# Both feed-forwards of the first block through Strassen's seven products in both matmuls, and the conditioning row products moved

**Profile.** One profiled execution on the slowest core, in us unless ns is written; L12 is line 12 of the kernel. 1 busy time (PEld: TensorE's weight loads), 2 busy tenths in 40 slices (PEclk: granted clock), 3 DMA queues, 4 the chain that ended last, 5 costly groups with the idle time before them and its releaser, 6 DMA issues.

```text
span 1868.6 us, 23771 instructions
## 1 busy us (share of the span) xinstructions
PE 1820.7 (97%) x8690; PEld 926.1 (50%) x8691; DVE 732.7 (39%) x1501; ACT 244.4 (13%) x506; POOL 207.3 (11%) x399
## 2 busy tenths in 40 slices
PE   9999999999999999999999999999999999999997
PEld 4466878744667777565433333333333333333332
DVE  4554453445536763297522122212222212222222
ACT  1411101114110000232101010101000101000101
POOL 0200000002006868422000000000000000000000
PEclk9999999999999999999999999999999999999999
DMA  8142443341448874316799999999999699999995
GB/s 323 68 180 98 180 181 136 113 193 68 180 191 319 325 287 185 130 46 268 284 424 427 428 429 428 429 429 428 429 429 428 252 425 428 429 427 429 428 427 240
DMA packets 41184, 558.13 MB, mean 299 GB/s; under 512 B 4599, under 2 KB 5495, under 8 KB 6557
## 3 DMA queue, kind: packets, MB, share of 16 engines
q1 hardware_dynamic: 40396, 556.06, 72.0%
q10 hardware_dynamic: 720, 1.18, 0.2%
HBM read 556.16 MB, written 1.06 MB: 298 GB/s over the span
## 4 chain that ended last, share of the span: by engine, by line
PE 68%; DMA 22%; DVE 7%; ACT 1%; issue 1%; DVEq 0%; SPq 0%; ACTq 0%; POOLq 0%
DMA mega<-in_exp_w 17%; PE PS L2270 12%; PE PS L1955 9%; PE PS L1977 8%; PE PS L2310 8%; PE PS L1639 7%; PE PS L1904 7%; DMA tenth<-in_exp_w 5%; PE PS L1816 3%; PE PS L2256 2%; PE PS L2154 1%; PE PS L2000 1%; PE PS L1994 1%; PE PS L2263 1%; PE PS L1610 1%
## 5 line engine op out<-in xcount | busy, mean ns | idle before, releaser
L2270 PE MATMUL PS<-mega,tb 128*64 128x512 f32 x1728 | 378.2, 593 | 9.0 <-POOLq L2434 8.2
L2270 PEld LDWEIGHTS PS<-mega,tb 128*64 128x64 f32 x1728 | 123.5, 137 | 258.3 <-issue 239.9
L1526 DVE TENSOR_SCALAR tmp<-PS 128x512 f32<-128x512 f32 x34 | 23.5, 692 | 557.1 <-PE PS L2270 557.1
L2310 PE MATMUL PS<-mega,tb 128*64 128x512 f32 x896 | 198.4, 595 | 0.0
L1639 PE MATMUL PS<-mega,hT 128*128 128x512 f32 (+2 forms) x416 | 171.1, 551 | 0.0
L1955 PE MATMUL PS<-hT,mega 128*128 128x256 f32 x736 | 161.0, 379 | 0.0
L1977 PE MATMUL PS<-mega,late 128*128 128x512 f32 x352 | 154.7, 593 | 0.0
L1955 PEld LDWEIGHTS PS<-hT,mega 128*128 128x128 f32 x736 | 139.5, 190 | 22.6 <-issue 4.3
L2310 PEld LDWEIGHTS PS<-mega,tb 128*64 128x64 f32 x896 | 61.9, 137 | 133.1 <-issue 128.0
L1639 PEld LDWEIGHTS PS<-mega,hT 128*128 128x128 f32 x416 | 74.6, 190 | 59.1 <-issue 47.0
L1977 PEld LDWEIGHTS PS<-mega,late 128*128 128x128 f32 x352 | 65.8, 190 | 75.8 <-issue 75.6
(11 more groups left out here) (496 smaller groups left out, 2026.9 us busy)
## 6 DMA issues: line engine op xcount, KB each, us to landing
mega<-in_exp_w SPq DMA_DIRECT2D x154, 2048.0 KB, 26.4
mega<-in_w_gate_up SPq DMA_DIRECT2D x22, 2048.0 KB, 9.0
tenth<-in_exp_w SPq DMA_DIRECT2D x19, 2048.0 KB, 29.3
late<-in_exp_w SPq DMA_DIRECT2D x19, 2048.0 KB, 28.4
mega<-in_ada_w SPq DMA_DIRECT2D x12, 2048.0 KB, 9.6
mega<-in_w_down SPq DMA_DIRECT2D x10, 2048.0 KB, 7.3
mega<-in_w_in_part SPq DMA_DIRECT2D x9, 2048.0 KB, 10.0
mega<-in_w_out SPq DMA_DIRECT2D x6, 2048.0 KB, 8.5
```

Of the source, the lines that this page charges most:

```text
L1526: ch.to(v.tensor_scalar(mgs, PS[:, 0, :], SWIGLU_LIMIT, None, ALU.min), g.m_gs, n + 1)
L2270: ins = pe.matmul(PS[64 * h:64 * h + 64, b, :], xg[:, o:o + 64], slot_of(r, s)[:, w:w + 512], start=False, stop=k == KC - 1, skip_group_ch ...
L2310: ins = pe.matmul(PS[64 * h:64 * h + 64, 2, :], aT[:, P * (c % 4) + 64 * (c // 4):P * (c % 4) + 64 * (c // 4) + 64], slot_of(r, s)[:, o:o ...
```

**Timings so far.**

| what | value |
|---|---|
| median of three | 1871.41 us (1870.27 to 1871.77) |
| the profiled execution | 1870.68 us, span 1868.6 us |
| TensorE matmul busy | 1820.7 us, 97% |
| VectorE busy | 732.7 us, 39% |
| ScalarE busy | 244.4 us, 13% |
| GpSimd busy | 207.3 us, 11% |
| DMA | 558.13 MB, mean 299 GB/s |
| first layer's feed-forward | from about 168 to 384 us of the span |
| second layer's feed-forward | from about 541 to 777 us |
| experts | from about 928 us to the end |

**Reference program.**

```python
for l in range(2):                                   # first block
    x = x + mix @ w_out[l]                           # attention mixers
    h = rms_norm(x, ffn_norm[l])
    gate, up = jnp.split(h @ w_gate_up[l], 2, -1)    # 1024 -> 2 x 2816
    x = x + (jax.nn.silu(gate) * up) @ w_down[l]     # 2816 -> 1024
mod = jax.nn.silu(c) @ ada_w + ada_b                 # second block, 1024 -> 6 x 1024
sh1, sc1, g1, sh2, sc2, g2 = jnp.split(mod, 6, -1)
hn = rmsnorm(h, mix_pre_g) * (1 + sc1) + sh1         # GLA and S5 mixers follow
h = h + g1 * rmsnorm(mix, mix_post_g)
hn2 = rmsnorm(h, ffn_pre_g) * (1 + sc2) + sh2        # top 4 of 32 experts follow
h = h + g2 * rmsnorm(moe_ffn(hn2), ffn_post_g)
```

**Modification.** Both layers now take blocks 1 to 10 of the gate and up product and all of the down product through seven products on quarters. The down product no longer alternates with the gate and up blocks: all 11 activations are kept, and the six down slots run after the last block, with seven PSUM banks adding up over all slots and VectorE combining them at the end. The products of neighbouring gate and up blocks alternate between two sets of three banks. The first two of the four weight sums are made by GpSimd in the first layer and by VectorE in the second. The conditioning moves to the first layer's feed-forward: `ada_w` comes transposed, and each of 48 chunks is one VectorE multiply and reduce against `silu(c)`, which is read from PSUM in blocks 1 to 10 and from SBUF afterwards; TensorE takes no part in it. The gate rows go out to memory and come back broadcast, and GpSimd multiplies them by the gains. The order of the loads and their slots change with this.

```diff
-FAST_LAYERS = 1
 FIRST, SIXTH, FIFTH, SEVENTH, THIRD, SECOND, FOURTH = range(1, 8)
-MODS = 6
+HALVES, MODS = 12, 6
+CHUNKS = (0, 4, 3, 4, 4, 3, 4, 3, 4, 3, 2, 3, 3, 3, 3, 2, 0)
+DN_SLOTS = (FF_BLOCKS + 1) // 2
+DOWN_ORDER = [(0, which) for which in (FIRST, SECOND, FOURTH, SIXTH, FIFTH, THIRD, SEVENTH)]
+for _j in range(1, DN_SLOTS - 2):
+    DOWN_ORDER += [(_j, which) for which in (FIRST, SECOND, SIXTH, FIFTH, FOURTH, THIRD, SEVENTH)]
+DOWN_ORDER += [(DN_SLOTS - 2, which) for which in (FIRST, SECOND, SIXTH, FIFTH, THIRD)]
+DOWN_ORDER += [(DN_SLOTS - 1, which) for which in (FIRST, SIXTH, SECOND, FIFTH, THIRD)]
+DOWN_ORDER += [(_j, which) for which in (SEVENTH, FOURTH) for _j in (DN_SLOTS - 2, DN_SLOTS - 1)]
+DOWN_BANK = {FIRST: 6, SECOND: 3, THIRD: 4, SIXTH: 5, FIFTH: 0, FOURTH: 1, SEVENTH: 2}
...
-            def modulated(m):
-                for i in range(2):
-                    n = 2 * m + i
-                    slot, use = PLACE[("ada", n), 1]
+            def chunk(n):
+                (h, c), m = divmod(n, 4), n // 8
+                slot, use = PLACE[("ada", h), 0]
+                if c == 0:
                     v.wait_ge(landed[slot], 16 * use + 16)
-                    if i == 0 and m >= 1:
-                        v.wait_ge(g.d_ps, m)
-                    wt = ring[:, slot, :].rearrange("p (k n) -> p k n", k=KC)
-                    link(v.tensor_scalar(macc[i], wt[:, 0, :], cs[:, 0:1], None, ALU.mult))
-                    for k in range(1, KC - 1):
-                        link(v.scalar_tensor_tensor(macc[i], wt[:, k, :], cs[:, k:k + 1], macc[i], ALU.mult, ALU.add))
-                    ins = v.scalar_tensor_tensor(macc[i], wt[:, KC - 1, :], cs[:, KC - 1:KC], macc[i], ALU.mult, ALU.add)
-                    link.to(ins, g.d_acc, n + 1)
+                at = 16 * (m // 3) + 8 * (m % 3) + n % 8
+                to = gate_columns[:, 8 * (m // 3) + n % 8:8 * (m // 3) + n % 8 + 1] if m % 3 == 2 else mc[:, at:at + 1]
+                wt = ring[:, slot, 1024 * c:1024 * c + 1024]
+                if n < sum(CHUNKS[:FF_BLOCKS]):
+                    halves_of = [t.rearrange("p (b n) -> p b n", b=2) for t in (c_junk, wt)]
+                    link(v.tensor_tensor_reduce(halves_of[0], PS[:, 6:8, :], halves_of[1], 0.5, 0.0, ALU.mult, ALU.add, to))
+                else:
+                    link(v.tensor_tensor_reduce(c_junk, c_row, wt, 0.5, 0.0, ALU.mult, ALU.add, to))
+                if c == 3:
                     v.sem_inc(freed[slot], 1)
...
+                def quarter_sums(quarter, total, n, which, there):
+                    ((b11, b12), (b21, b22)), (s1, s2, s4) = quarter, total
+                    there()
                     if 1 in which:
-                        slot, use = PLACE[("gu", i), l]
-                        v.wait_ge(landed[slot], 16 * use + 16)
-                        link.to(v.tensor_tensor(wsum1, b12, b11, ALU.subtract), g.t_w, n + 1)
-                        link.to(v.tensor_tensor(wsum2, b22, wsum1, ALU.subtract), g.t_w, n + 2)
+                        link.to(v.tensor_tensor(s1, b12, b11, ALU.subtract), g.t_w, n + 1)
+                    if 2 in which:
+                        link.to(v.tensor_tensor(s2, b22, s1, ALU.subtract), g.t_w, n + 2)
                     if 3 in which:
-                        link.to(v.tensor_tensor(b12, b22, b12, ALU.subtract), g.t_w, n + 3)
-                        link.to(v.tensor_tensor(wsum4, b21, wsum2, ALU.subtract), g.t_w, n + 4)
+                        v.wait_ge(g.t_w, n + 1)
+                        link.to(v.tensor_tensor(b12, b22, b12, ALU.subtract), g.t_x, n + 1)
+                    if 4 in which:
+                        v.wait_ge(g.t_w, n + 2)
+                        link.to(v.tensor_tensor(s4, b21, s2, ALU.subtract), g.t_x, n + 2)
+
+                def next_sums(i, which):
+                    if l == 0 and which[0] < 3:
+                        which = which[2:]
+                    if not which:
...
+                def act_sums(j):
+                    n = 4 * (DN_SLOTS * l + j)
+                    a11, a12, a21, a22 = (act_tiles(j, l, t, h) for t in range(TT) for h in range(2))
+                    s1, s2, s3, s4 = (act_sum(j, i) for i in range(4))
+                    link.to(v.tensor_tensor(s1, a21, a22, ALU.add), g.s_s, n + 1)
+                    link.to(v.tensor_tensor(s2, s1, a11, ALU.subtract), g.s_s, n + 2)
+                    link.to(v.tensor_tensor(s4, a12, s2, ALU.subtract), g.s_s, n + 3)
+                    link.to(v.tensor_tensor(s3, a11, a21, ALU.subtract), g.s_s, n + 4)
+
+                def condition(b, first, last):
+                    if l == 0:
+                        for n in range(sum(CHUNKS[:b]) + first, sum(CHUNKS[:b]) + min(last, CHUNKS[b])):
+                            chunk(n)
+
+                def first_block():
...
                 def fast_block(i):
-                    n = l * (FF_BLOCKS - 1) + i - 1
+                    n, q = fast_before(l, i), 3 * (i % 2)
                     us0, us1 = us_T[:, 0:256], us_T[:, 256:512]
+                    condition(i, 0, 1)
                     v.wait_ge(g.e_e, 3 * n + 2)
                     link(v.tensor_tensor(p16, e1, e6, ALU.add))
+                    condition(i, 1, 2)
+                    if l == DEPTH - 1:
+                        v.wait_ge(g.p_p, 7 * n + FIFTH)
+                    next_sums(i, (1,))
                     v.wait_ge(g.p_p, 7 * n + SEVENTH)
-                    link.to(v.tensor_tensor(p167, PS[:, 6, 0:256], e1, ALU.add), g.s_v, n + 1)
+                    link.to(v.tensor_tensor(p167, PS[:, q + 2, 0:256], e1, ALU.add), g.s_v, n + 1)
...
+                    condition(i, 2, 3)
                     v.wait_ge(g.p_p, 7 * n + THIRD)
-                    link(v.tensor_tensor(us0, PS[:, 5, 0:256], p16, ALU.add))
+                    link(v.tensor_tensor(us0, PS[:, q + 1, 0:256], p16, ALU.add))
+                    condition(i, 3, 4)
+                    next_sums(i, (3,))
                     v.wait_ge(g.s_th, l * (2 * FF_BLOCKS - 1) + 2 * i)
-                    link(v.scalar_tensor_tensor(th_T[:, 0:256], th_T[:, 0:256], 1.0, PS[:, 4, 0:256], ALU.add, ALU.mult))
+                    link(v.scalar_tensor_tensor(th_T[:, 0:256], th_T[:, 0:256], 1.0, PS[:, q, 0:256], ALU.add, ALU.mult))
                     v.wait_ge(g.p_p, 7 * n + FOURTH)
...
-                    if i >= 2:
-                        v.wait_ge(g.s_dn, l * FF_BLOCKS + i - 1)
-                    link.to(v.scalar_tensor_tensor(act_T[i % 2], th_T, 0.5, us_T, ALU.mult, ALU.mult), g.s_actv, l * FF_BLOCKS + i + 1)
-                    if i + 1 < FF_BLOCKS:
-                        weight_sums(i + 1, (1, 3))
...
+                def down_slot(j):
+                    if j >= 1:
+                        v.wait_ge(g.p_v, slot_done(l, j - 1))
+                    act_sums(j + 1)
+                    condition(FF_BLOCKS + j, 0, 1)
+                    v.wait_ge(g.p_v, down_done(l, j, FIFTH))
+                    down_sums(j + 1, (1, 2))
+                    if j + 1 == DN_SLOTS - 1:
+                        down_sums(j + 1, (3, 4))
+                    condition(FF_BLOCKS + j, 1, 2)
+                    if j + 1 < DN_SLOTS - 1:
+                        down_sums(j + 1, (3,))
+                        v.wait_ge(g.p_v, down_done(l, j, FOURTH))
+                        down_sums(j + 1, (4,))
+                    condition(FF_BLOCKS + j, 2, 3)
+
+                def summed_up(done, between):
+                    r1, r2 = th_T, us_T
+                    (x00, x01), (x10, x11) = ([x[:, t, 512 * nh:512 * nh + 512] for nh in range(2)] for t in range(TT))
+
+                    def product(which):
+                        v.wait_ge(g.p_v, down_done(l, DN_SLOTS - 1, which))
+                        return PS[:, DOWN_BANK[which], :]
+
+                    v.wait_ge(g.s_re, 2 * l + 2)
+                    link(v.tensor_tensor(x00, x00, r1, ALU.add))
+                    link(v.tensor_tensor(r1, r1, product(SIXTH), ALU.add))
+                    link(v.tensor_tensor(x00, x00, product(SECOND), ALU.add))
+                    link(v.tensor_tensor(r2, r1, product(FIFTH), ALU.add))
+                    link(v.tensor_tensor(x01, x01, r2, ALU.add))
+                    done(0, v.tensor_tensor(x01, x01, product(THIRD), ALU.add))
+                    link(v.tensor_tensor(x11, x11, product(FIFTH), ALU.add))
+                    between()
+                    link(v.tensor_tensor(r1, r1, product(SEVENTH), ALU.add))
+                    link(v.tensor_tensor(x10, x10, r1, ALU.add))
+                    link(v.tensor_tensor(x11, x11, r1, ALU.add))
+                    done(1, v.tensor_tensor(x10, x10, product(FOURTH), ALU.add))
+
+                first_block()
+                for i in range(1, FF_BLOCKS):
...
+                def down_product(j, which):
+                    m, n = sums_of(l, FF_BLOCKS - 1 + j), 4 * (DN_SLOTS * l + j)
+                    if which == FIRST:
+                        if (("dn", j), l) in PLACE:
```

(188 more changed lines are left out.)

414 lines of the change are left out of this document (189 added, 225 removed).

**Estimate beforehand.** TensorE was taken to bound the feed-forwards where the change acts. Savings of 13.0, 18.9 and 10.1 us made 42.0 us, against 2 to 5 us of waits; forecast 1833 us, range 1826 to 1845 us.

**Outcome.** The kernel now needs 1.2% less time.

The changed kernel takes 1851.74 us (median of four, 1844.4 to 1853.14) against 1871.59 us on the same chip: a ratio of 0.9883, with a 95% interval of 0.9871 to 0.9895. It is faster by 19.9 us, less than half of the 42.0 us in the prediction's sum, and outside the predicted range.

A forecast was written before the change was run, and what follows sets the result against it.

The forecast's parts named there:

- the prediction's sum: TensorE's path loses 13.0 us in second-layer gate and up blocks, 18.9 us in down products, 10.1 us in conditioning: 42.0 us.
- 2 to 5 us of waits in all: Waits expected in the first layer, at each feed-forward's start and at the turn to down: 2 to 5 us together.
- the places that the prediction named: First layer's VectorE load, each feed-forward's start, and the turn from gate and up to down; 2 to 5 us together.
- an unlikely way to a slower kernel: First-layer VectorE and GpSimd slow each other, blocks take 16.5 us, further losses follow: about 1877 us; chance of slower 0.04.
- VectorE just keeps up: First-layer blocks: VectorE needs about 10 us plus handshakes per block, against TensorE's 12.5 us.

**Why the prediction was too low.**

**The forecast of a faster kernel, and what is removed, were right.** The kernel became 19.9 us faster; the prediction had 42.0 us leave TensorE's path, most of them in the gate and up and the down products, and 1833 us as the time. The down product takes 66.15 us a layer instead of 75.6 us, and ten gate and up blocks of 12.51 us take 125.06 us where nothing stalls them, in the first layer with four conditioning chunks moved to later blocks. Experts and DMA passed the earlier start on in full: 20.3 us of lead when the mixers' output product starts, 20.3 us at the end.

**The step that failed is "2 to 5 us of waits in all".** Waits and the slow stretches behind them took 21.7 us in the profiled execution: 10.6 us in the second layer, 4.9 us at the first layer's start and 6.2 us at the entry to the second block's mixers. Of the places that the prediction named for its 2 to 5 us, the first layer showed a loss; the turn from gate and up to down showed none in either layer.

**The main cause of the shortfall is a burst of VectorE work in a block that had become short.** The eight VectorE operations that build the S5 output matrices stand behind block 4 of the second layer, in one piece; before, they stood in one piece behind block 7 and cost TensorE nothing. A block with its down chunk was 20.7 us of TensorE; now a block is 12.5 us, and VectorE was already busy for 44.36 of the 50 us ahead of the burst. The burst took 11 us, TensorE stood idle for 8.4 us, and the next products ran at half clock. With the same operations spread one per block, the kernel took 1840.49 us, 31.7 us faster than before instead of 19.9 us, and the layer's ten blocks 127.0 us instead of 136.2 us. The prediction had priced VectorE in the first layer only, and left the second layer's output matrices out.

**GpSimd beside VectorE doubled that burst.** An operation of 0.69 us took up to 2.72 us while GpSimd made its tables. With GpSimd held until the burst was over, the burst took 5.3 us and TensorE's waits in that layer fell from 8.4 to 2.3 us, yet the kernel's time of 1849.09 us is not clear of the 1851.74 us without the hold: the deferred tables slowed VectorE afterwards, and the mixers took 92.2 us instead of 86.1 us. The prediction had named this mutual slowing for the first layer, but only as an unlikely way to a slower kernel, and gave it nothing in its sum.

**"VectorE just keeps up" in the first layer was right on average and wrong at the start.** From 209 us on TensorE had no gap there, with VectorE busy for 94.80 of 104 us: 11.4 us per block of 12.5 us, where the prediction had estimated about 10 us. The chunks took their estimated 1225 ns; sums with both inputs in SBUF were stretched beside GpSimd (a mean of 1060 ns where 424 ns was the shortest). But VectorE entered the blocks late: block 0's own work kept it until 188.8 us, while TensorE began block 1 at about 183.7 us, and seven of the chunks stood in the first two blocks. With four of these moved to later blocks the kernel took 1845.6 us, 6.7 us more gain by the medians and 3.9 us by the end of the second layer's feed-forward in the traces. With both this and the spread burst it took 1836.65 us, 37.0 us faster than before: 17 of the 22 missing microseconds came back, some 12 us of them in the two feed-forwards and 2 us behind them by the traces (the traced executions differ by 14.3 us, the medians by more).

**The entry to the mixers was not priced at all.** Behind the second layer's last down product, the second half of the rows gets its last additions, its norm and its scaling on VectorE while TensorE waits. In the kernel after, the tables of GpSimd still ran there, and VectorE's operations were stretched. VectorE's timeline of the kernel after:

```profile
759.23 0.22 DVE L898 SCALAR_TENSOR_TENSOR st<-st 128x1 f32<-128x1 f32 x1
759.48 0.16 DVE L900 SCALAR_TENSOR_TENSOR st<-st 128x1 f32<-128x1 f32 x1
759.67 1.05 DVE L898 SCALAR_TENSOR_TENSOR st<-st 128x1 f32<-128x1 f32 x1
...
762.07 1.64 DVE L1419 TENSOR_SCALAR mega<-x,st 128x1024 f32<-128x1024 f32 x1
```

The scaling took 0.75 us before. The lead fell from 26.5 us at the last down product to 22.9 us at the second transposes, and to 20.3 us behind the products that follow, where the granted clock was 0.71 and then 0.61 from 760 to 770 us. GpSimd had ended its tables before this point in the old kernel, and the time that the feed-forward saved is time that they lack now. With GpSimd held here until the scaling was done, the stretch from the last down product to the mixers' first products took 13.1 us instead of 19.0 us (12.8 us in the old kernel). So GpSimd beside VectorE is the cause, the slower clock behind it included, and the new order of the sums costs at most 0.3 us. The kernel's time did not move (1852.24 us), as the tables then ran beside the mixers and stretched them from 86.1 to 92.5 us. How the 5.9 us split between stretch and clock is not shown: filling TensorE's waits kept the clock up and brought nothing.

**What to carry to other kernels.**

When a change shortens TensorE's stages, price everything that the other engines do beside them against the new length, stage by stage and burst by burst: here both helpers fitted the average, and removing one burst and one crowded start gave 17 us. Spread such work in the smallest pieces before reducing it. Count an operation of VectorE with two inputs in SBUF at the stretched length wherever GpSimd works beside it, and do not expect a pause of GpSimd to help while its work is only put off: two such pauses each cut the stall that they aimed at, and most of it came back in the mixers.

**What the runs showed of the hardware.**

- VectorE beside GpSimd: the sum of two 256-column tiles in SBUF (L1328) took between 424 and 2221 ns, with a mean of 1060 ns in the first layer. The sum with one input in PSUM (L1334) kept 425 ns, and the conditioning chunk that reads its row from PSUM kept 1225 ns over 34 instances. Groups of VectorE from 184 to 309 us, kernel after:

```profile
L913 DVE CUSTOM_DVE_ANT_0 tenth<-PS,mega 128x1024 f32<-128x1024 f32 x34 | 41.6, 1225 | 1.2
...
L1328 DVE TENSOR_TENSOR hT<-hT 128x256 f32<-128x256 f32 x10 | 10.6, 1060 | 0.5 <-DVE st L913 0.2
...
L1334 DVE TENSOR_TENSOR hT<-PS,hT 128x256 f32<-128x256 f32 x9 | 3.8, 425 | 2.7 <-PE PS L2065 2.5
```

  The Trainium skill, "GPSIMD Engine Reference", Specifications, says that GpSimd shares its SBUF interfaces with VectorE and that they contend when a VectorE instruction has two SBUF inputs or runs in a two-port mode. This trace agrees for two SBUF inputs: 1060 against 425 ns here. The scaling of 128x1024, which reads one tensor from SBUF, took 1.64 us beside GpSimd and 0.75 us with GpSimd held; in which mode it ran no run here shows.
- A wait of TensorE costs more than its length: behind 8.4 us of idle, 32 records of products took 6.26 us, where 32 took 3.74 us at full clock.
